# Early value pages and token rows, w_out's units after the last decode values, and a first gather by chunks that signals half of gate group 0

### What is the reference?

```python
# h = x + W_out concat[FoX(xn), HGRN2(xn), MemXAttn(xn)],  y = h + HierMoE(RMSNorm(h))
k_all = jnp.concatenate([cache_fox_k[l][page_table].reshape(Bd, P, FOX_HEADS, HEAD_DIM), fk], axis=1)
v_all = jnp.concatenate([cache_fox_v[l][page_table].reshape(Bd, P, FOX_HEADS, HEAD_DIM), fv], axis=1)
fox_o = fox_attend(fq, k_all, v_all, ...)            # sample tokens: 8 batches x 8 pages of 128 keys
mem_o = memory_attend(mq, cache_mem_k[l], cache_mem_v[l])
hs = hs + merge_heads(fox_o, hgrn_o, hg, mem_o, g_hgrn_out[l], w_out[l])   # cat @ w_out

def hier_moe(xn, ...):                               # top-1 of 4 groups, then top-2 of its 8 experts
    g_sel = jnp.argmax(g_logits, axis=-1)
    top_v, top_i = lax.top_k(e_in, TOP_K)
    expert = g_sel[:, None] * EXPERTS_PER_GROUP + top_i
    return expert_dispatch(x, expert, gate, w_gate, w_up, w_down)   # (silu(xb@w_gate[e]) * (xb@w_up[e])) @ w_down[e]
```

### What does the change do?

Five of the first batch's value pages are loaded once block 50 of the projections is done, into ring places that overlap a weight buffer of which that block was the last user; the last w_in block gets a place of its own (`w_last`), and the ring is turned by 6 places. The rows of x are loaded before and right after the memory's first keys in place of after the second batch's key pages, and w_out's first HGRN part goes ahead of the second batch's key pages. VectorE turns 2 key pages in place of 4 before it gates the HGRN heads. In the last batch the 20 products of `rest_prompt(0, t)` stand all behind `decode_values`. The routing forms `chosen` first, by fewer instructions, and ScalarE scales the second row tile before its Exp. The first gather is cut 5, 4 and 7 chunks; TensorE signals when the first half of group 0 (k below 4) is done, and the first halves of three up units are loaded on that signal. The unit (3, 0) of the first quad is loaded ahead of unit (2, 1).

```diff
--- before.py
+++ after.py
@@ -196,7 +196,10 @@
         vring = [view(WORK + s * FW, FW) for s in range(VRING)]
 
         def vpage(b, g):
-            return vring[(NPG * b + g) % VRING]
+            return vring[(NPG * b + g + 6) % VRING]
+
+        V_EARLY = 5
+        w_last = view(WORK + 8704, KC, P)
 
         vnew = view(TOK + 8 * FW, FW)
         qk_new = view(RAW, 16, NS)
@@ -413,6 +416,8 @@
         h_out = sem("h_out")
         ff_filled = sem("ff_filled")
         units_used = sem("units_used")
+        half_used, HALF_USED0 = cols_filled, 1
+        half_in, HALF_IN0 = rows_in, 144
         last_in, LAST_IN0 = wo_in + [x_again], (64, 64, 64, 48 + DECAY_IN)
         picked_set = sem("picked_set")
         pg_set = sem("pg_set")
@@ -649,7 +654,7 @@
                     sp.dma_start(decay_b[HB * a:HB * (a + 1), t, 0:PAST // 4].rearrange("p (g k) -> p g k", k=32), old[:, a]).then_inc(x_again, 16)
                     sp.dma_start(decay_b[HB * a:HB * (a + 1), t, PAST // 4:], decay[HB * t:HB * (t + 1), PAST:KEYS]).then_inc(x_again, 16)
             sp.wait_ge(blk_filled, 50)
-            sp.dma_start(wslot[0][:, :, 0:P], w_in_d[:, :, gt0 + 5 * P:gt0 + 6 * P]).then_inc(w_in_slot[0], 16)
+            sp.dma_start(w_last, w_in_d[:, :, gt0 + 5 * P:gt0 + 6 * P]).then_inc(w_in_slot[0], 16)
             def load_wo_hgrn(n):
                 sp.dma_start(wo_hgrn[n % 2], w_out_d[:, 6:12, n * 512:(n + 1) * 512]).then_inc(wo_in[n % 2], 16)
 
@@ -661,21 +666,25 @@
                 if g == 4:
                     sp.wait_ge(hn_done, NN)
                 load_key_page(0, g, True)
+            def load_tokens(t, n):
+                sp.dma_start(h_tok[0:n, t, :], x_tok_d[t]).then_inc(x_again, 16)
+
+            assert no == N_ROWS_OUT
+            sp.wait_ge(out_done, 16 * no)
+            sp.wait_ge(x_again, DECAY_IN)
+            load_tokens(0, P)
             sp.wait_ge(pa_out, NU)
             load_key_page(0, K_EARLY, True)
             load_mem_keys(0, True)
-            assert no == N_ROWS_OUT
-            sp.wait_ge(out_done, 16 * no)
-            sp.wait_ge(x_again, DECAY_IN)
+            load_tokens(1, P)
+            load_tokens(2, NS)
+            sp.wait_ge(gate_done, 2)
+            load_wo_hgrn(0)
             for g in range(4):
                 load_key_page(1, g)
-            sp.wait_ge(gate_done, 2)
-            load_wo_hgrn(0)
             load_mem_keys(1)
             for g in range(4, NPG):
                 load_key_page(1, g)
-            for t, (t0, n) in enumerate(TILES):
-                sp.dma_start(h_tok[0:n, t, :], x_tok_d[t]).then_inc(x_again, 16)
             load_wo_hgrn(1)
             for b in range(2, NB):
                 for g in range(NPG):
@@ -746,9 +755,21 @@
 
             sp.wait_ge(lg_filled, NWO)
             sp.dma_start(ahead.rearrange("p (k n) -> p k n", n=FFW), w_gate_r[1, 1]).then_inc(group_in[1], 16)
+
+            def load_first_up(x, half, sem_in):
+                rows = slice(4 * half, 4 * half + 4)
+                sp.dma_start(group_unit(2, x).rearrange("p (k n) -> p k n", n=FFW)[:, rows, :],
+                             w_up_r[x, 0, :, rows, :]).then_inc(sem_in, 16)
+
+            sp.wait_ge(half_used, HALF_USED0 + 1)
+            for x in (0, 2, 3):
+                load_first_up(x, 0, half_in)
             sp.wait_ge(units_used, 1)
+            for x in (0, 2, 3):
+                load_first_up(x, 1, group_in[2])
+            load_unit(0, 3, 0)
             for g in range(2, GROUPS):
-                for x in (0, 2, 3, 1):
+                for x in ((1,), (2, 3, 1), (0, 2, 3, 1), (0, 2, 3, 1))[g - 2]:
                     if x == 1:
                         sp.wait_ge(units_used, g)
                     load_unit(0, g, x)
@@ -878,13 +899,15 @@
 
 
             pool.wait_ge(ptrow_in, 16)
-            pool.wait_ge(blk_filled, NFILL)
-            pool.wait_ge(mk_loaded, 16)
+            pool.wait_ge(blk_filled, 50)
 
             def load_values(b, g):
                 used = NPG * b + g - VRING
                 if used >= 0 and (g == 0 or used % NPG == 0):
                     pool.wait_ge(d_pv, used // NPG + 1)
+                if (b, g) == (0, V_EARLY):
+                    pool.wait_ge(blk_filled, NFILL)
+                    pool.wait_ge(mk_loaded, 16)
                 page = pool.value_load(ptab_row[0:1, ds(b * NPG + g, 1)], min_val=0, max_val=POOL - 1)
                 pool.dma_start(vpage(b, g), v_pages[ds(page, 1)].rearrange("g t n -> t (g n)")).then_inc(v_in[b % 2], 16)
 
@@ -1162,10 +1185,10 @@
                                scale=rstd[0:w, 5 + t:6 + t]).then_inc(h_scl, 1)
 
             scale_rows(0, P)
+            scale_rows(1, P)
             for n, (o, i) in enumerate(((rw[:, :, 0:NG], rw[:, :, 0:NG]), (rw[:, :, 60:61], rw[:, :, 60:61]))):
                 act.wait_ge(rt_sub, n + 1)
                 act.activation(o, i, ACT.Exp).then_inc(rt_exp, 1)
-            scale_rows(1, P)
 
             def pair_act(p, last=False):
                 act.wait_ge(units_used, p * GPQ + 2)
@@ -1556,11 +1579,11 @@
 
             queries(0)
             dve.wait_ge(blk_filled, NFILL)
-            for g in range(4):
+            for g in range(2):
                 page_out(0, g)
             dve.wait_ge(sig_done, 1)
             dve.tensor_tensor(cat[:, 6:6 + HG, :], cat[:, 6:6 + HG, :], raw[:, HGT:HGT + HG, :], ALU.mult).then_inc(gate_done, 1)
-            for g in range(4, NPG):
+            for g in range(2, NPG):
                 page_out(0, g)
 
             def pages_out(b, pages):
@@ -1650,12 +1673,17 @@
             step(dve.scalar_tensor_tensor(out=e2, in0=o1, scalar=NEG, in1=e_in, op0=ALU.mult, op1=ALU.add))
             one_hot(o2, e2, m2, tmp)
             dve.tensor_tensor(dd, m2, m1, ALU.subtract).then_inc(rt_sub, 1)
+            step(dve.tensor_tensor(e2, o1, o2, ALU.add))
+
+            def in_group(out, o):
+                return dve.tensor_tensor(out.rearrange("p t (g e) -> p t g e", g=NG),
+                                         o.rearrange("p t (a e) -> p t a e", a=1).to_broadcast([P, 3, NG, EPG]),
+                                         g1.rearrange("p t (g a) -> p t g a", a=1).to_broadcast([P, 3, NG, EPG]), ALU.mult)
+
+            in_group(chosen, e2).then_inc(moe_prep, 1)
             for n, o in enumerate((o1, o2)):
-                c = choice[:, :, n, :].rearrange("p t (g e) -> p t g e", g=NG)
-                for g in range(NG):
-                    ins = dve.tensor_tensor(c[:, :, g, :], o, bc(g1[:, :, g:g + 1], EPG), ALU.mult)
+                ins = in_group(choice[:, :, n, :], o)
             step(ins)
-            dve.tensor_tensor(chosen, choice[:, :, 0, :], choice[:, :, 1, :], ALU.add).then_inc(moe_prep, 1)
             step(dve.memset(slot_of[:, :, :], 0.0))
             dve.wait_ge(consts_set, N_CONSTS + 1)
             dve.tensor_scalar(by_half(h_scaled[0:NS, 2, :]), in_halves(h_tok[0:NS, 2, :]), rstd[0:NS, 7:8], None, ALU.mult).then_inc(h_scl, 1)
@@ -2110,7 +2138,7 @@
                 if n % 3 == 0:
                     loads = (160, 176, 176, 192, 192, 224, 208, 240)[n // 3]
                     pe.wait_ge(w_in_slot[slot], loads)
-                project(n % 2, T, xT, wslot[slot], n % 3 * P, between=between)
+                project(n % 2, T, xT, w_last if n == NLAST - 1 else wslot[slot], n % 3 * P, between=between)
 
             for n in range(NLAST):
                 last_block(n)
@@ -2275,19 +2303,13 @@
             for b in range(NB):
                 more = b + 1 < NB
 
-                def rest_rows(*ks):
-                    if not more:
-                        rest_prompt(0, 0, ks)
-
                 hgrn_prompt(b, 0)
                 max_row(b)
                 hgrn_prompt(b, 1)
-                rest_rows(0, 1)
                 max_spread(b)
                 hgrn_prompt(b, 2)
                 hgrn_sample(b, 3 * (b % 2))
                 hgrn_prompt(b, 3)
-                rest_rows(2, 3)
                 probs_in(b)
                 hgrn_prompt(b, 4)
                 hgrn_sample(b, 3 * (b % 2) + 1)
@@ -2296,12 +2318,12 @@
                     mem_keys_in(b + 1, 1)
                 hgrn_sample(b, 3 * (b % 2) + 2)
                 hgrn_prompt(b, 5)
-                rest_rows(*range(4, HF + HM))
                 decode_values(b)
                 if more:
                     decode_scores(b + 1)
                 else:
-                    rest_prompt(0, 1, range(HF + HM))
+                    for t in range(2):
+                        rest_prompt(0, t, range(HF + HM))
                 decode_heads(b)
 
 
@@ -2326,8 +2348,8 @@
                     if (n, t) in ((1, 0), (3, 1)):
                         advance(3 if n == 1 else 11)
             tile_logits(NWO - 1)
+            pe.matmul(PS[:, 5, 128:128 + SLOTS], ones[:, :], tri_le[:, 0:SLOTS], start=True, stop=True)
             pe.wait_ge(moe_prep, 2)
-            pe.matmul(PS[:, 5, 128:128 + SLOTS], ones[:, :], tri_le[:, 0:SLOTS], start=True, stop=True)
```

(9 more changed lines are left out.)

### What did one profiled run look like?

The page is one execution under the profiler, slowest core; times in us unless marked ns, Lnnn a source line. Parts: engine busy times, 40 slices in busy tenths (PEclk is TensorE's granted clock), DMA queues, the critical chain, the costliest instruction groups (busy, mean ns, idle before and its releaser), DMA issues.

```text
span 1826.1 us, 22897 instructions
## 1 busy us (share of the span) xinstructions
PE 1441.0 (79%) x9330; PEld 803.5 (44%) x9330; DVE 478.5 (26%) x1239; ACT 200.4 (11%) x460; POOL 83.1 (5%) x147
## 2 busy tenths in 40 slices
PE   7999999999997799899766657656766757657646
PEld 6877777776775345455431222321312314122111
DVE  3116674542135465410301102011020110100201
ACT  3010101003322212111200000000000000000000
POOL 2000000310001222100000000000000000000000
PEclk9999999999998899999887888887987878877877
DMA  7642333432444999771799999999999999999996
GB/s 262 188 134 75 108 134 103 144 120 70 132 132 168 370 368 399 264 288 59 288 428 428 428 428 429 429 430 429 429 430 429 428 429 429 428 430 429 429 426 217
DMA packets 120185, 555.31 MB, mean 304 GB/s; under 512 B 11791, under 2 KB 65136, under 8 KB 94704
## 3 DMA queue, kind: packets, MB, share of 16 engines
q1 hardware_dynamic: 111648, 517.75, 70.9%
q0 software_dynamic: 8464, 36.54, 5.5%
HBM read 545.32 MB, written 8.72 MB: 303 GB/s over the span
## 4 chain that ended last, share of the span: by engine, by line
PE 64%; DMA 30%; DVE 3%; issue 1%; SPq 1%; POOL 0%; ACT 0%; DVEq 0%; POOLq 0%; ACTq 0%
PE PS L1799 21%; PE PS L2380 16%; DMA arena<-in_w_up_e_dram 9%; DMA arena<-in_w_down_e_dram 9%; DMA arena<-in_w_gate_e_dram 8%; PE PS L2421 7%; PE PS L2234 4%; DMA arena<-in_w_out_dram 2%; PE PS L2216 2%; PE PS L1853 1%; DMA arena<-in_cache_mem_k_dram 1%; DMA front<-in_cache_fox_k_dram 1%; PE PS L2149 1%; PE PS L2191 1%; PE PS L2360 1%
## 5 line engine op out<-in xcount | busy, mean ns | idle before, releaser
L1799 PE MATMUL PS<-arena 128*128 128x288 f32 (+1 forms) x1728 | 445.3, 407 | 1.0 <-ACT arena L956 0.5
L2380 PE MATMUL PS<-arena 128*32 128x512 f32 x1792 | 288.7, 728 | 197.7 <-DMA arena<-in_w_up_e_dram 130.7
L1799 PEld LDWEIGHTS PS<-arena 128*128 128x128 f32 x1728 | 321.6, 191 | 93.0 <-issue 20.8
L2380 PEld LDWEIGHTS PS<-arena 128*32 128x32 f32 x1792 | 70.2, 131 | 407.8 <-issue 194.3
L2421 PE MATMUL PS<-arena 128*32 128x512 f32 x872 | 141.5, 730 | 113.6 <-DMA arena<-in_w_down_e_dram 113.6
L2380 PE MATMUL PS<-front,arena 128*32 128x512 f32 x256 | 144.3, 728 | 0.0
L2421 PEld LDWEIGHTS PS<-arena 128*32 128x32 f32 x872 | 37.6, 131 | 211.3 <-issue 123.4
L1713 DVE TENSOR_TENSOR arena<-arena,PS 128x512 f32<-128x512 f32 x8 | 5.5, 688 | 402.7 <-PE PS L2380 402.7
L1723 DVE TENSOR_TENSOR arena<-arena,PS 128x512 f32<-128x512 f32 (+1 forms) x96 | 65.6, 684 | 159.5 <-PE PS L2360 159.5
L2344 PE MATMUL PS<-arena 128*128 128x128 f32 x768 | 92.5, 280 | 1.4 <-DVE arena L1687 1.4
L2344 PEld LDWEIGHTS PS<-arena 128*128 128x128 f32 x768 | 89.0, 195 | 8.5 <-issue 6.7
(11 more groups left out here) (364 smaller groups left out, 1270.6 us busy)
## 6 DMA issues: line engine op xcount, KB each, us to landing
arena<-in_w_gate_e_dram SPq DMA_DIRECT2D x56, 2048.0 KB, 14.9
arena<-in_w_up_e_dram SPq DMA_DIRECT2D x56, 2048.0 KB, 15.1
arena<-in_w_down_e_dram SPq DMA_DIRECT2D x53, 2048.0 KB, 15.4
arena<-in_cache_fox_v_dram POOLq DMA_DIRECT2D x64, 384.0 KB, 8.8
arena<-in_w_in_dram SPq DMA_DIRECT2D x6, 3072.0 KB, 10.8
front<-in_w_gate_e_dram SPq DMA_DIRECT2D x8, 2048.0 KB, 23.1
front<-in_w_up_e_dram SPq DMA_DIRECT2D x8, 2048.0 KB, 23.8
arena<-in_cache_fox_k_dram SPq DMA_DIRECT2D x40, 384.0 KB, 11.5
```

The source lines that it names most:

```text
L1799: last = pe.matmul(PS[0:m, bank, 0:w], wt[:, k, c:c + m], rhs[:, k, :], start=(k == 0), stop=(k == KC - 1))
L2380: last = pe.matmul(PS[x * SLOTS:(x + 1) * SLOTS, which, :], xgT[:, kk, x * SLOTS:(x + 1) * SLOTS], wt[:, k, :], start=(kk == 0), stop=(kk ...
```

### How fast was the old version?

| what | before |
|---|---|
| time, median of 3 runs | 1825.1 us (1823.36 to 1826.8) |
| time of the profiled execution | 1827.75 us |
| span of the profiled execution | 1826.1 us |
| TensorE busy | 1441.0 us (79%) |
| VectorE busy | 478.5 us (26%) |
| moved by DMA | 555.31 MB, mean 304 GB/s |
| DMA from the 21st of 40 slices on (913 us to the end) | 426 to 430 GB/s in each slice but the last, 217 |
| chain that ended last | PE 64%, DMA 30%, DVE 3% |

### What was predicted before the run?

The prediction took the expert-weight stream, at 426 to 430 GB/s from about 913 us, to set the pace, so its earlier start is the gain. Terms of 8, 8, 6 and about 1 us sum to 23 us: 1803 us, range 1793 to 1815 us.

### Did it help?

Faster: a run takes 1.3% less time than it did.

| what | before | after |
|---|---|---|
| time, median | 1825.95 us (1823.36 to 1830.61, 4 runs) | 1802.31 us (1801.12 to 1803.19, 4 runs) |
| ratio, after to before | | 0.9867, 95% interval 0.9846 to 0.9889 |
| span of the profiled execution | 1826.1 us | 1799.5 us |

The change made the kernel 23.6 us faster. Here is the page of the profile after: the span, TensorE's line of the busy times, the bytes by slice (45.0 us each here), and the engines' shares of the chain.

The account below looks back on a forecast made before the run.

Parts of the forecast that it names:

- the term that was too small: Decode loop: five value pages and first rows of x, 3.0 MB, move into idle time; 8 us saved at 364 GB/s.
- The second term: Last batch: with the products behind the values, decode work runs under the wait for w_out's rest; about 8 us saved.
- The third term: Expert stage: half signal at 889.4 us, not 895.5 us, saves 6 us; shorter routing about 1 us.
- the sum of 23 us: Whole kernel: gains of decode loop, last batch and expert stage together, less a little for waits that reappear: 1803 us.
- the strongest case for a slower end: Early loads delay second batch's key pages; half loads leave stream waiting for group 1, 7 us lost: 1832 us; slower 0.03.

### Why was the prediction right in sum, and off in two of its terms?

The prediction put the time at 1803 us, and 1802.31 us was measured. It took the gain as the distance by which the stream of expert weights starts earlier, for the stream runs at its full rate to the end. The full rate held: in both kernels all slices from the 22nd of 40 on but the last move 426 to 430 GB/s. On this the Trainium skill, page "HBM Reference", section "Specifications (TRN2)", says that a core streaming alone measures about 425 GB/s; this trace agrees, with 426 to 430 GB/s.

The main cause is the decode loop's first three batches: five value pages and the rows of x were moved out of them, into time ahead of the loop in which the DMA engines had little to do (a share of 0.12 from 540 to 572 us before, 0.26 with the change). With these loads late again the kernel took 1815.33 us, so they are worth 13.0 us. The prediction counted 8 us, 3.0 MB at 364 GB/s. This is the term that was too small, and the step that was off is the count of the bytes: it took in only the first rows of x, 1.05 MB, while all three pieces of x moved, 2.36 MB. The two later pieces were issued at 570.08 and 570.59 us, over 5 us ahead of w_out at 576.01 us. With the value pages that makes 4.3 MB, 11.9 us at the same rate (an estimate), and in the traces the last batch's scores start 11.9 us later in the loop when these loads are late (167.3 us in place of 155.4 us). So the way that was forecast, bytes over the rate, accounts for nearly all of it. That rests on the agreement of the sizes; no run parted the value pages from the rows of x, or the bytes from the order in which the loads then stand. The late rows of x also held the SyncE queue for 9.7 us while they were issued, but the DMA engines were full then (a share of 1.02 to 1.03 from 590 to 620 us), so that this cost time of its own is not shown.

The prediction also held that the later batches stay bound by transfers. That is not what stands in the chain: before, one wait of 20.2 us for w_out and another of 20.2 us for the memory keys of the third batch; with the change the first is 16.7 us and the second is gone. From there on TensorE sets the pace in both kernels, with 19.4 to 20.4 us a batch (busy for 19.2 to 20.0 of each 20 us from 660 to 720 us), and a late start is not made up. The two limits lie close together, though. With the change the DMA engines are at a share of 1.03 there too (398 to 401 GB/s), and the last batch waits for key pages again and gives back 1 to 2 us. In four other traced kernels whose loop is the same up to that point, TensorE took in the second batch's memory keys 1.4 to 2.5 us earlier in the loop than with the change, and the last batch's scores came at 154.6 to 156.0 us all the same: a further lead is lost again.

The same term left out that w_out was put in front of the second batch's key pages. With this order undone alone the kernel took 1805.52 us, about 3 us more than the change, though the intervals overlap; its last batch's scores start 158.1 us into the loop, outside those 154.6 to 156.0 us.

The second term, 8 us for the last batch, was right, in mechanism and size. TensorE had waited 16 us for w_out's rest in front of the softmax; behind the values, the decode work runs under that load. With the products put back the kernel took 1810.64 us, 8.3 us more, and from the last batch's scores to its heads 45.4 us passed, as before, in place of 35.6 us.

The third term, 6 us for the expert stage and 1 us for a shorter routing, was too large. It had TensorE tell when half of group 0 is done (the half signal), so that the stream of weights starts earlier. The step that failed is that an earlier start passes to the end whole. The stream started 9.65 us after the gather's start in place of 14.20 us, 4.6 us earlier and not 6 us, since the gather of 5 chunks took 5.76 us and not 4.4 us (TensorE's granted clock was 0.50 for its first 4 us). The routing became 0.7 us shorter (from the last addition to the rows to the gather 12.8 us in place of 13.5 us), but w_out's stage ahead of it became 1.0 us longer (76.1 us in place of 75.1 us), so that the routing's share was gone. And the stream then ran dry: from 900 to 904 us the DMA share is 0.60, since the next unit's place in the ring is still in use by the group in work; with the thin stretch behind it that loses about 2.8 us (an estimate from the rates). Of the 4.6 us, 1.4 us arrive in the two traces, and four traces that have this part scatter by 3 us from the gather to the end (943.2 to 946.3 us, with 944.7 us before). With the first quad put back as before, the kernel took 1805.6 us, 3.3 us more, with overlapping intervals. So this part is worth between nothing and some 3 us, and the runs do not say it closer.

Two more runs took this part to pieces. Without the half signal alone the kernel took 1808.58 us, 0.9894 of the kernel before of the same runs; the whole part undone is at 0.9893. So with its other pieces alone this part gains nothing. In the trace it even loses, with 951.1 us from the gather's start to the end in place of 944.5 us: the stream starts 16.7 us after the gather's start, with 9 chunks in place of 8 in front of group 0's end, and the unit that group 2 waits for lands 16.7 us after group 1's end (10.4 us with the change), behind the unit that was loaded ahead of it. That unit's place by itself is worth nothing while the half signal is there: with the unit put back alone, the kernel took 1802.71 us.

So the sum of 23 us came out, 23.6 us measured, but that it came so close is luck: one term was too small by 5 us, an order worth about 3 us was left out, and one term was too large by 4 to 7 us. The losses on undoing the parts one by one (13.0, 3.2, 8.3 and 3.3 us) add up to more than 23.6 us, so the parts are not independent or some sizes are off by a microsecond or two. Of the strongest case for a slower end, one half, that the early loads delay the second batch's key pages, did not come: the second batch's scores start 34.5 us into the loop with the change and 40.6 us before. The other half, a stream that waits for its ring, did come, and cost about 3 us of the 4.6 us (the estimate above) and not 7 us.

### What carries over to other kernels?

In a loop whose steady pace belongs to an engine, look at the first batches by themselves: transfers that can go into idle time ahead of the loop are worth about their bytes over the rate there (here 11.9 us estimated, 13.0 us measured), and a late first batch is not made up afterwards. Count every load that the edit moves. Put work that waits for a load behind the chain that could run under that load, not in front of it. When a stream through a ring starts earlier, follow the ring to the first place that is not free: the early start is worth only what the ring can take until then.

### What did the runs show of the hardware that was not expected?

The time to issue a DMA on the SyncE queue was longer with many loads issued ahead of it. The sample rows of x, 0.26 MB, took 0.43 us to issue ahead of the loop and 4.26 us behind the second batch's key pages, and the third batch's first four key pages were issued within 5.6 us with the change and within 12.0 us in the kernel with late loads, waits for their places included. As the queue issues in order, every load behind waits as well. The Trainium skill, page "DMA: Bandwidth & Descriptors", section "Issuing engines are not separate DMA queues", says that the time to initiate a DMA is usually small relative to the DMA itself; ahead of the loop that is so, where the first batch's memory keys took 0.43 us to issue and landed 4.1 us after that. Behind the key pages it is not, with 4.26 us to issue what 364 GB/s move in 0.7 us (an estimate).
